# Choosing experts from 64 pair sums, with ranks decoded from the position

### Which function is being tuned?

```python
def one_block(xb):
    q = (xb @ wq).astype(jnp.float32).reshape(P_BLOCK, P_HEADS, 2, half)
    s1 = jnp.einsum('thd,nd->thn', q[:, :, 0], k1f)
    s2 = jnp.einsum('thd,nd->thn', q[:, :, 1], k2f)
    v1, i1 = lax.top_k(s1, P_TOPK)          # 16 of 128
    v2, i2 = lax.top_k(s2, P_TOPK)
    cand = (v1[..., :, None] + v2[..., None, :]).reshape(P_BLOCK, P_HEADS, P_TOPK * P_TOPK)
    cidx = (i1[..., :, None] * P_NKEYS + i2[..., None, :]).reshape(P_BLOCK, P_HEADS, P_TOPK * P_TOPK)
    sc, sel = lax.top_k(cand, P_TOPK)
    eidx = jnp.take_along_axis(cidx, sel, axis=-1)
    gate = jax.nn.softmax(sc, axis=-1)
    ...
```

### What was edited?

The pair sums are kept in a packed row of 64: rank 0 of the first side with 16 of the second, ranks 1 to 3 with 8 each, ranks 4 to 7 with 4 each, ranks 8 to 15 with 1 each. They are formed for all nine tiles at once, with one addition for each of the four groups. The row's rank is found by comparing the position with the sixteen row starts (`>=`), multiplied by differences of neighbouring indices and summed; the column's rank is the position masked with 15, 7, 3 or 0, by a shift of 15 that three comparisons give.

```diff
--- before.py
+++ after.py
@@ -47,7 +47,12 @@
 SLOTS = NG * HEADS * TOPK
 
 
-C_ID, C_BLK, C_IOTA, C_TRI, C_TRIS, C_OWN, C_SEL, C_HOT, C_END = 0, 128, 256, 384, 448, 480, 488, 496, 624
+C_ID, C_BLK, C_IOTA, C_TRI, C_TRIS, C_OWN, C_SEL, C_HOT, C_FROM, C_END = 0, 128, 256, 384, 448, 480, 488, 496, 624, 640
+
+
+PAIR_ROWS = ((0, 1, 16), (1, 4, 8), (4, 8, 4), (8, 16, 1))
+PAIR_FROM = [sum(w * (min(z, r) - a) for a, z, w in PAIR_ROWS if a < r) for r in range(TOPK)]
+PAIRS = sum(w * (z - a) for a, z, w in PAIR_ROWS)
 
 
 class Chain:
@@ -1513,15 +1518,17 @@
         sc = sb("psc", [P, AHEAD, NT, NK])
         top = sb("ptop", [P, 2, NT, TOPK])
         idx = sb("pidx", [P, 2, NT, TOPK], U32)
-        idf = sb("pidf", [P, 2, NT, TOPK], BF16)
+        id1 = sb("pid1", [P, NT, 1 + TOPK], BF16)
+        ids = sb("pids", [P, 2, NT, TOPK], BF16)
         picked = sb("ppicked", [P, 2 * NT, TOPK, TOPK], BF16)
-        iota = sb("piota", [P, TOPK], BF16)
-        cand = sb("pcand", [P, NT, TOPK, TOPK])
+        iota, row_from = sb("piota", [P, TOPK], BF16), sb("prow_from", [P, TOPK], BF16)
+        cand = sb("pcand", [P, NT, PAIRS])
         best = sb("pbest", [P, NT, TOPK])
         expo = sb("pexpo", [P, NT, TOPK])
         pos = sb("ppos", [P, NT, TOPK], U32)
-        half = sb("phalf", [P, 2, NT, TOPK], U32)
-        halff = sb("phalff", [P, 2, NT, TOPK], BF16)
+        width, column = sb("pwidth", [P, NT, TOPK], U32), sb("pcolumn", [P, NT, TOPK], U32)
+        fifteen = sb("pfifteen", [P, NT, TOPK], U32)
+        place = sb("pplace", [P, 2, NT, TOPK], BF16)
         tot = sb("ptot", [P, NT])
         w_loaded = [sem("wq_loaded0"), sem("wq_loaded1")]
         kept_stored = [sem("kept_stored0"), sem("kept_stored1")]
@@ -1674,9 +1681,11 @@
                     dve.wait_ge(seq, n_seq - k)
 
 
-                for x in (idx[:, :, BLK, :], best[:, BLK, :], pos[:, BLK, :]):
+                for x in (idx[:, :, BLK, :], top[:, :, BLK, :], best[:, BLK, :], pos[:, BLK, :], id1[:, :, 0:1]):
                     step(dve.memset(x, 0))
+                step(dve.memset(fifteen[:], TOPK - 1))
                 step(dve.tensor_copy(iota[:], m.const[:, C_IOTA:C_IOTA + TOPK]))
+                step(dve.tensor_copy(row_from[:], m.const[:, C_FROM:C_FROM + TOPK]))
                 after(0)
 
                 def best16(values, out, where, tiles):
@@ -1704,33 +1713,47 @@
                                lambda t, i: top[0:tile_rows(t), s, t, 8 * i:8 * i + 8],
                                lambda t, i: idx[0:tile_rows(t), s, t, 8 * i:8 * i + 8], tiles)
                         after(0)
-                        dve.tensor_copy(idf[:, s], idx[:, s]).then_inc(sc_used, 1)
-                    for t in tiles:
-                        r = tile_rows(t)
-                        step(dve.tensor_tensor(cand[0:r, t], top[0:r, 0, t, :].unsqueeze(2).broadcast_to([r, TOPK, TOPK]),
-                                               top[0:r, 1, t, :].unsqueeze(1).broadcast_to([r, TOPK, TOPK]), ALU.add))
+                        dve.tensor_copy(ids[:, 1] if s else id1[:, :, 1:1 + TOPK], idx[:, s]).then_inc(sc_used, 1)
+                    for a, z, w in PAIR_ROWS:
+                        shape = [P, NT, z - a, w]
+                        step(dve.tensor_tensor(
+                            cand[:, :, PAIR_FROM[a]:PAIR_FROM[a] + w * (z - a)].rearrange("p t (a b) -> p t a b", b=w),
+                            top[:, 0, :, a:z].unsqueeze(3).broadcast_to(shape),
+                            top[:, 1, :, 0:w].unsqueeze(2).broadcast_to(shape), ALU.add))
+                    dve.wait_ge(sc_used, 2 * h + 2)
+                    step(dve.tensor_tensor(ids[:, 0], id1[:, :, 1:1 + TOPK], id1[:, :, 0:TOPK], ALU.subtract))
                     after(0)
                     if h >= 1:
                         dve.wait_ge(expd, h)
                         gate_sums(h - 1, dve, step, after)
-                    best16(lambda t: cand[0:tile_rows(t), t].rearrange("p a b -> p (a b)"),
+                    best16(lambda t: cand[0:tile_rows(t), t, :],
                            lambda t, i: best[0:tile_rows(t), t, 8 * i:8 * i + 8],
                            lambda t, i: pos[0:tile_rows(t), t, 8 * i:8 * i + 8], tiles)
                     after(0)
 
                     dve.tensor_tensor(expo[:], best[:], best[:, :, 0:1].broadcast_to([P, NT, TOPK]), ALU.subtract).then_inc(centred, 1)
-                    step(dve.tensor_scalar(half[:, 0], pos[:], 4, None, ALU.logical_shift_right))
-                    step(dve.tensor_scalar(half[:, 1], pos[:], 15, None, ALU.bitwise_and))
+                    step(dve.tensor_scalar(width[:], pos[:], float(PAIR_FROM[8]), 2.0, ALU.is_ge, ALU.mult))
+                    step(dve.tensor_copy(place[:, 0], pos[:]))
+                    after(1)
+                    step(dve.scalar_tensor_tensor(width[:], pos[:], float(PAIR_FROM[4]), width[:], ALU.is_ge, ALU.add))
                     after(0)
-                    step(dve.tensor_copy(halff[:], half[:]))
+                    step(dve.scalar_tensor_tensor(width[:], pos[:], float(PAIR_FROM[1]), width[:], ALU.is_ge, ALU.add))
                     after(0)
-
+                    step(dve.tensor_tensor(width[:], fifteen[:], width[:], ALU.logical_shift_right))
+                    after(0)
+                    step(dve.tensor_tensor(column[:], pos[:], width[:], ALU.bitwise_and))
+                    after(0)
+                    step(dve.tensor_copy(place[:, 1], column[:]))
+                    after(0)
+
+                    shape = [P, NT, TOPK, TOPK]
+                    for s, against, how in ((0, row_from, ALU.is_ge), (1, iota, ALU.is_equal)):
+                        step(dve.tensor_tensor(picked[:, s * NT:s * NT + NT], place[:, s].unsqueeze(3).broadcast_to(shape),
+                                               against[:].unsqueeze(1).unsqueeze(1).broadcast_to(shape), how))
+                    after(0)
                     shape = [P, 2 * NT, TOPK, TOPK]
-                    step(dve.tensor_tensor(picked[:], halff[:].rearrange("p s t k -> p (s t) k").unsqueeze(3).broadcast_to(shape),
-                                           iota[:].unsqueeze(1).unsqueeze(1).broadcast_to(shape), ALU.is_equal))
-                    after(0)
                     step(dve.tensor_tensor(picked[:], picked[:],
-                                           idf[:].rearrange("p s t k -> p (s t) k").unsqueeze(2).broadcast_to(shape), ALU.mult))
+                                           ids[:].rearrange("p s t k -> p (s t) k").unsqueeze(2).broadcast_to(shape), ALU.mult))
                     after(0)
                     for s, dst in enumerate((m.e1, m.e2)):
                         step(dve.tensor_reduce(dst[:, :, h * TOPK:h * TOPK + TOPK], picked[:, s * NT:s * NT + NT], AX, ALU.add))
@@ -2434,6 +2457,7 @@
     large = exact + (np.log(np.maximum(dist, 1).astype(np.float32) / np.float32(exact))
                      / np.float32(math.log(128 / exact)) * np.float32(32 - exact)).astype(np.int32)
     bucket = np.where(dist < exact, dist, np.minimum(large, 31))
+    c[:, C_FROM:C_FROM + TOPK] = np.array(PAIR_FROM, np.float32)[None, :]
     c[0:32, C_HOT:C_HOT + WIN] = np.arange(32)[:, None] == bucket[None, :]
     t = np.arange(T)
     scan = np.where(t < TP, t % GC != 0, (t - TP) % TS != 0).astype(np.float32)[None, :]
```

### What does the profiler show before the change?

The page is one execution under the profiler, slowest core; times in us unless marked ns, Lnnn a source line. Parts: engine busy times, 40 slices in busy tenths (PEclk is TensorE's granted clock), DMA queues, the critical chain, the costliest instruction groups (busy, mean ns, idle before and its releaser), DMA issues. The chain is left out here.

```text
span 4533.1 us, 58126 instructions
## 1 busy us (share of the span) xinstructions
PE 3933.8 (87%) x21975; PEld 3713.7 (82%) x21975; DVE 2888.6 (64%) x4993; ACT 1200.9 (26%) x1883; POOL 1170.1 (26%) x704
## 2 busy tenths in 40 slices
PE   4999755759999699994666998999999999999998
PEld 2897544648888599993555998999999999999998
DVE  2001335352222369999997768788878688888884
ACT  2112324121111222224884212222222222222221
POOL 0001000000000122223774223333433244444440
PEclk8999767579999899997998999999999999999999
DMA  2110210011112022211335557777777588788872
GB/s 97 42 42 27 80 25 19 11 42 43 42 42 76 20 63 69 69 62 59 167 148 180 158 167 241 233 229 230 240 238 227 166 254 253 243 247 250 255 243 73
DMA packets 538695, 608.91 MB, mean 134 GB/s; under 512 B 223713, under 2 KB 446865, under 8 KB 534435
## 3 DMA queue, kind: packets, MB, share of 16 engines
q1 hardware_dynamic: 460875, 328.00, 24.5%
q0 software_dynamic: 73728, 268.47, 17.5%
q10 hardware_dynamic: 3936, 10.44, 0.6%
HBM read 535.78 MB, written 71.57 MB: 134 GB/s over the span
## 5 line engine op out<-in xcount | busy, mean ns | idle before, releaser
L2257 DVE TENSOR_TENSOR xn<-xn,ps 128x400 f32<-128x400 f32 x816 | 459.5, 570 | 274.8 <-PE ps L79 274.7
L77 PE MATMUL ps<-x_act_high,x_v_high 128*128 128x400 f32 x1664 | 574.5, 345 | 15.2 <-DVE xn L2257 11.4
L77 PE MATMUL ps<-hn_high,x_u_high 128*128 128x400 f32 x1664 | 574.1, 345 | 9.2 <-DVE x_u_low L2188 9.2
L78 PE MATMUL ps<-x_act_low,x_v_high 128*128 128x400 f32 x1664 | 573.4, 345 | 0.0
L79 PE MATMUL ps<-x_act_high,x_v_low 128*128 128x400 f32 x1664 | 573.0, 344 | 0.0
L78 PE MATMUL ps<-hn_low,x_u_high 128*128 128x400 f32 x1664 | 571.6, 343 | 0.0
L79 PE MATMUL ps<-hn_high,x_u_low 128*128 128x400 f32 x1664 | 570.2, 343 | 0.0
L2180 POOL DMA_INDIRECT row_ring<-in_u_rows,row_index x256 | 346.8, 1355 | 573.1 <-DVE row_hid L2214 511.2
L2180 POOL DMA_INDIRECT row_ring<-in_v,row_index x256 | 352.8, 1378 | 509.4 <-DVE row_out L2223 472.2
L77 PEld LDWEIGHTS ps<-x_act_high,x_v_high 128*128 128x128 f32 x1664 | 313.9, 189 | 15.9 <-DVE xn L2257 11.7
L2223 DVE SCALAR_TENSOR_TENSOR row_out<-row_ring,row_hid,row_out 128x1024 f32<-128x1024 f32 x256 | 323.8, 1280 | 0.0
(11 more groups left out here) (349 smaller groups left out, 8109.9 us busy)
## 6 DMA issues: line engine op xcount, KB each, us to landing
xn<-in_u SPq DMA_DIRECT2D x128, 512.0 KB, 4.3
xn<-in_v SPq DMA_DIRECT2D x128, 512.0 KB, 6.0
gates<-gm_out SPq DMA_DIRECT2D x25, 2048.0 KB, 6.3
x_g<-gates SPq DMA_DIRECT2D x52, 800.0 KB, 7.3
wg_raw<-in_w_m SPq DMA_DIRECT2D x24, 512.0 KB, 3.7
kept<-kept_act ACTq DMA_DIRECT2D x24, 400.0 KB, 2.4
k_g<-gates SPq DMA_DIRECT2D x12, 800.0 KB, 7.9
k_act<-kept SPq DMA_DIRECT2D x24, 400.0 KB, 3.2
```

Of the source, the lines that this page charges most:

```text
L77: pe.matmul(out, w[0], x[0], start=first, stop=False)
L78: pe.matmul(out, w[0], x[1], start=False, stop=False)
L2257: dve.tensor_tensor(m.xd[:, j, a:z], m.xd[:, j, a:z], m.ps[:, 4 + x % 4, 0:DCH], ALU.add).then_inc(added, 1)
```

### What were the times without the change?

| what | value |
|---|---|
| time, median of 3 runs | 4530.71 us (4529.45 to 4531.64) |
| time of the profiled execution | 4534.9 us |
| its span | 4533.1 us |
| PE busy | 3933.8 us (87%) |
| DVE busy | 2888.6 us (64%) |
| ACT busy | 1200.9 us (26%) |
| POOL busy | 1170.1 us (26%) |
| mean granted clock of TensorE | 0.933 |

### What was predicted before the run?

VectorE was taken to set the expert stage's end, 2084.8 us; at 9.2 us less a head it would wait for TensorE's scores and end at 2055.7, 29 us sooner, giving 4,501.5 us, range 4,494 to 4,509.

### Did it help?

The edit hardly moved the run time (-0.43%).

| what | after | before, same session |
|---|---|---|
| time, median | 4513.12 us (6 runs, 4508.81 to 4514.56) | 4531.18 us (6 runs, 4529.21 to 4534.12) |
| ratio | 0.9957, 95% interval 0.9947 to 0.9967 | |
| time of the profiled execution, its span | 4513.42, 4511.3 us | 4534.9, 4533.1 us |
| DVE busy | 2812.1 us | 2888.6 us |
| PE busy | 3938.8 us | 3933.8 us |

A forecast was written before the change was run, and what follows sets the result against it.

The forecast's parts named there:

- scores, not VectorE, would come last in most heads: Expert-choosing stage: with some 9 us off each head VectorE waits for scores, since TensorE needs 55.1 us a head.
- The price of a head: VectorE's work per head in the expert stage: net 9.2 us less, 48.8 instead of 58.
- The search: VectorE's search of pair sums, per head: about 7.7 us for 64 values instead of 16.65 for 256, 8.9 less.
- The additions: Pair sums in each head: nine additions of 256 become four of 72 to 216 values, about 1.9 us less.
- the decode: Each head: seven small operations for three, with the subtraction of neighbouring indices (0.25 us), 1.4 us more.
- VectorE would wait for the last scores too: Stage's end: behind the last scores, landing at 2018.8, stand 36.9 us instead of 46.1; end 2055.7, 29 us sooner.
- the change would act on the stage alone: Change acts between about 1,617 and 2,085 us; later stages follow unchanged and shift by 29 us.
- The rival, a lower granted clock: After the stage: 1.3% more time over 2,448 us costs 32 us and gives 4,534; slower had chance 0.02.

### Why the prediction had the main mechanism right and the size too large

In the stage that chooses experts TensorE makes the scores of eight heads, two sets of 128 a head, ScalarE copies them, and VectorE searches them. VectorE sets the end of this stage. The main cause of the measured 18 us is that VectorE's search of the pair sums got shorter: its last head, from the search of the last scores on, takes 9.8 us less (36.2 for 46.0), and it starts 16.8 us sooner, counted from the first score copy, because VectorE no longer falls behind the scores in the heads before. Before, it turned to the last scores 20.0 us after they had landed, and now 3.3. Together the stage is 26.6 us shorter in the profiles (441.1 for 467.7). The rest of the saving in the other heads became waiting, since TensorE's scores come no faster. Against the 26.6 us stands a loss in the stages ahead, which the change doesn't touch: one stretch there is 3.0 to 4.8 us longer in every profiled execution with the wider constants. By the means of all runs the kernel is 20.5 us faster; what separates that from 26.6 beyond the 3 or 4 us of the width isn't assigned.

- **That scores, not VectorE, would come last in most heads: right.** VectorE's busy time fell from 57.58 to 49.24 us in a middle stretch of 58 us, and it now waits about 8.2 us a head for scores. With three of TensorE's products moved behind the last scores, the last head's second search started 28 us sooner and the kernel took 4504.8 us, 8.3 less than after.
- **The price of a head, 9.2 us less: nearly right.** It measured 9.8 (46.0 to 36.2 us in the last head). The search fell from 16.65 to 7.64 us, where 7.7 was forecast on a straight line from the 128 and 256 value searches. The additions take 0.96 us instead of 3.08, 2.1 less where 1.9 was forecast, and the decode 1.9 us instead of 0.75, 1.2 more where 1.4 was forecast. With 256 pair sums formed and searched again in the new code the kernel took 4547.5 us, 34 more than the kernel after and 16 more than the kernel before: the gain is the search's length. The stage was 9.6 us longer there than before, so the rest of the new code is by itself a loss.
- **That VectorE would wait for the last scores too and end 36.9 us after they land, which gave 29 us: this step failed.** It doesn't wait there, and ends 39.6 us after them. The forecast spread 385.6 us evenly over seven heads, 55.1 each. In fact the second scores of middle heads are copied 56.7 us apart and the last two only 45.1, as TensorE has no further query's product to make ahead of the last scores. VectorE's own way from one such search to the next took 48.4 us, which fits into 56.7 and not into 45.1. So the last scores land at 2022.5 us, and VectorE turns to them at 2025.8. That is 3.3 us lost, of which 0.7 came back as the tail was 36.2 us and not 36.9. Of the 48.4 us, 2.2 are a small cast that stood still beside a GpSimd operation (2.41 us instead of 0.24 in the last head), so without that the lag would have been some 1.1 us, an estimate. The stage became 26.6 us shorter, not 29.
- **That the change would act on the stage alone, with everything behind it unchanged and 29 us sooner: this failed too, ahead of the stage, and it is the larger miss.** It was read off the diff's instructions, and left out that sixteen more columns of constants move everything behind them in SBUF by 64 bytes a partition. In a stretch of 144 us in the attention stages three profiled executions with the old width agree within 0.1 us, and five with the new width take 3.0 to 4.8 us more, in the kernel before as in the kernel after. With the row starts set by memsets and the old width, the mean time was 4.0 us less (interval 1.3 to 6.7), and with only the width of the kernel before changed 3.0 us more (0.5 to 5.4). By what way the width does it wasn't tried and stays open. In the first pair of profiles the first score copy came 3.8 us later. Behind the stage the forecast held: 2449.3 us followed instead of 2448.3, and 2444.6 to 2450.8 over all eight profiles, in no order of the width.
- **The range, 4,494 to 4,509: missed by 4 us.** The kernel as changed has a mean of 4511.5 us over 11 runs, 20.5 (18.7 to 22.3) less than before, and without the wider constants 24.5 (22.1 to 27.0). The first median, 18.1 less, stood just below the small end of the first of these, so a part of the miss is the draw. The range was 7.5 us either way; in the stage the error was 2.5 us, while single runs of one kernel lie 6 to 12 us apart, though its stage repeats within 0.2 us.
- **The rival, a lower granted clock: it didn't happen.** The mean granted clock was 0.935 after and 0.933 before.

### What carries over to other kernels?

Where one engine feeds another through a short ring, a saving in the consumer is worth only its last round and the lag that it had piled up; look at when each product lands, round by round, since a mean pace hides a short last round. After such a saving the gain is in the schedule: moving 26 us of TensorE's side work behind the last scores brought 8 us more, until TensorE's own work was the end. And a wider constant table can cost time in a stage that has nothing to do with the change, here 3 us or more in one stretch of 144: set small tables some other way, and give the untouched stages a share of the range.

### What did the runs show of the hardware?

The searches by eights are linear in the row down to 64 values: one `FIND_INDEX8` takes 206 ns at 64 values, 273 at 128 and 406 at 256, so 1.05 ns for each further value from 64 to 128 (67 / 64) and 1.04 from 128 to 256 (133 / 128). What is left at no values is near 140 ns, an estimate on that line, so one such instruction costs half at 64 values of what it costs at 256, not a quarter. By tile, the first two from the kernel after, the third from the kernel before:

```profile
L1697 DVE FIND_INDEX8 ppos<-pbest,pcand x72: 205/206/208, 1650.3 to 2041.4; 128x8 uint32<-128x64 f32 x64, 32x8 uint32<-32x64 f32 x8
L1697 DVE FIND_INDEX8 pidx<-ptop,psc x144: 272/273/276, 1624.2 to 2029.7; 128x8 uint32<-128x128 f32 x128, 32x8 uint32<-32x128 f32 x16
```
```profile
L1688 DVE FIND_INDEX8 ppos<-pbest,pcand x72: 405/406/408, 1650.3 to 2059.8; 128x8 uint32<-128x256 f32 x64, 32x8 uint32<-32x256 f32 x8
```

A small VectorE operation can stand still for as long as a GpSimd operation lasts. Timeline of the kernel after, in the second head, in the last but one, and in the last one, where GpSimd is through (the same cast of 144 values):

```profile
1716.22 2.38 POOL L1612 TENSOR_TENSOR wq_low<-xn,wq_high 128x1024 fp32r<-128x1024 f32 x1 [6.28 <-ACT wq_high L1624]
1716.28 2.40 DVE L1746 CAST pplace<-pcolumn 128x144 bf16<-128x144 uint32 x1
...
1999.72 2.38 POOL L1612 TENSOR_TENSOR wq_low<-xn,wq_high 128x1024 fp32r<-128x1024 f32 x1 [6.29 <-ACT wq_high L1624]
1999.78 2.41 DVE L1746 CAST pplace<-pcolumn 128x144 bf16<-128x144 uint32 x1
...
2048.16 0.24 DVE L1746 CAST pplace<-pcolumn 128x144 bf16<-128x144 uint32 x1
```

The cast takes 2.40 us beside GpSimd and 0.24 alone; its mean over the eight heads is 1.86 us. Before, it was the large product that met GpSimd, and both were held in turn:

```profile
1724.06 4.96 DVE L1729 TENSOR_TENSOR ppicked<-phalff,piota 128x4608 bf16<-128x4608 bf16 x1
1727.28 4.00 POOL L1605 TENSOR_TENSOR wq_low<-xn,wq_high 128x1024 fp32r<-128x1024 f32 x1 [12.45 <-ACT wq_high L1617]
1729.06 4.64 DVE L1732 TENSOR_TENSOR ppicked<-ppicked,pidf 128x4608 bf16<-128x4608 bf16 x1
```

GpSimd's subtraction starts at 1727.28 under the comparison and takes 4.00 us instead of 2.40; the product behind it takes 4.64 us instead of 2.56. The Trainium skill, in "Advanced Engine Details and Errata", section "VectorE Performance Modes", says that the second VectorE port to SBUF is shared with GpSimd, so that its instructions and those of VectorE that use both ports block each other. These rows agree that the one stands still while the other runs, for the cast and for the product, which reads two tensors; which ports they use no row shows. In the kernel after it costs nothing in most heads, where VectorE waits for scores anyway. In the last but one it does: no wait for scores follows, and the last head starts later by the 2.2 us.
